# Expert rounds of any four experts, a re-ordered ring, a shorter routing chain and a last round in column blocks, in a two-layer encoder

## The chip, the cores and the metric

The kernel runs on one core of one Trainium2 chip. The metric is the device time of one execution in microseconds (us); it is measured several times and the median is taken. One further execution is profiled, and all rows below are of that one.

## The reference, cut to what matters

The input is 256 tokens of 1024 float32 values; everything is computed in float32, in two layers.

```python
for l in range(DEPTH):                      # DEPTH = 2
    h = rms_norm(x, attn_norm[l])
    mq, mkv, mkr, sq, sk, sv, dq, dk, dv = split(h @ w_in[l])
    o = concat([mla_mixer(...6 heads), swa_mixer(...6 heads), diff_mixer(...4 heads)])
    x = x + o @ w_out[l]
    x = x + hier_moe(rms_norm(x, ffn_norm[l]), ...)
return rms_norm(x, final_norm)

def hier_moe(t, ...):                       # 4 groups of 8 experts
    g_idx = argmax(t @ w_rg + b_rg)         # one group for each token
    e_in = (t @ w_re + b_re)[its group]
    top_val, top_idx = top_k(e_in, 2)       # two experts inside the group
    top_w = softmax(top_val) * softmax(g_logits)[g_idx]
    for every expert:                       # 1024 -> 256 -> 1024
        y += (silu(t @ w_gate) * (t @ w_up) * weight) @ w_down
```

The weights of the 32 experts are 100.7 MB in each layer, and all of them are read, since every expert has some token.

## The kernel before

**Memory.** All large weights pass through one ring in on-chip memory, `ring`, of ten buffers of 2 MB (`NBUF`, L77). In the first half of a layer the buffers hold other things: buffers 0 to 4 the input projection `w_in` and the small up-projections, 5 the rotated queries and later the transposed probabilities, 6 and 7 the output projection `w_out`, 8 the transposed normalised input `hT` and the low-rank rows, 9 temporaries, probabilities and the turned queries and keys of two head groups.

**The expert stream.** An expert round takes four experts. Its weights are six units of 2 MB: four of gate and up weights, two of down weights (columns 0 to 511, and 512 to 1023, of the output). A layer has 8 rounds (`NIT`), so 48 units (`NUNIT`), loaded in that order by SyncE's DMA queue (`pass_loads`, L482). The first ten units go into the buffers as attention gives them up: SyncE waits on the semaphore `freed_attn`, to which TensorE adds one at four points of a layer: at the first transpose of the last keys (`turn_qk(9)`), at the first matmul of the last quarter of the output projection, at the first router matmul, and after the last router matmul. Unit n goes to buffer n modulo 10. From unit 10 on, a load waits until TensorE has finished with the unit that held the buffer (`freed`).

**A round.** Tokens are gathered by a matmul with a 0/1 matrix `pick` (`gather`, L551), VectorE moves them out with a gain (`gather_out`, L1353), TensorE does gate and up (`gate_up`, L804), ScalarE and VectorE form the hidden values, TensorE transposes them and does the down projection (`project_down`, L818), ScalarE and VectorE copy the result out, and TensorE scatters it into four accumulating banks (`scatter`, L831). The accumulators start as x itself, by a matmul with the identity (`start_from_x`, L571). In a narrow round each of the four experts has 32 token slots and works in its own 32 columns of the array; in a wide round two experts share 64 slots and 64 columns, so that two matmuls stand side by side instead of four. Layer 1 has no wide round; layer 2 has three, at positions 1, 3 and 5 (`WIDE`, L35). Rounds are groups of four neighbouring experts (`QUAD`, L34), and shared slots can only be had by neighbouring pairs. If a bin (an expert or a pair) has more tokens than slots, the whole 48 units are loaded and worked on again (`npass`).

**The routing chain.** After the output projection, TensorE transposes x of token tile 0 (`turn_h`, L541), does its router matmuls (L768), two `start_from_x`, then transposes tile 1, does its router matmuls and a third `start_from_x`. ScalarE sums the squares of tile 0 (L884), VectorE those of tile 1 (L1076), between its move-out of the transposed rows (L1084) and the first step that reads the logits (L1264). GpSimd forms the two inverse norms (L1005, L1007). Some 25 small VectorE instructions follow, up to `member` (L1302 to L1307: which token uses which of the 38 bins), then the weights of the tokens (L1311 to L1330). TensorE counts ranks from `member` by five matmuls (L780 to L784), does the fourth `start_from_x`, and gathers the first round. VectorE makes `key` (L1359) and `pick` (L1334) from the ranks.

**Attention.** A loop over 20 softmax maps and 4 steps of drain (`t_`) keeps TensorE, VectorE and ScalarE in turn. The last two jobs of the input projection and the turning of the last keys lie inside it: `values_out(8)` and `values_out(9)` after step 0 and 8 (ScalarE), the rotation of these keys at steps 1 and 9 (`rope(l, 10 + tt, ...)`, L1092), job 9 spread over steps 3 to 8 (`FILL`), `turn_qk(9)` at step 10 (L633) and its move-out at step 11.

**The end.** VectorE and ScalarE copy the accumulators to x, sum squares, GpSimd forms the norms, VectorE multiplies by norm and gain (L1424), and two DMAs of 512 KB write the result.

## Time and profile before

| | us |
|---|---|
| median of 3 runs | 749.45 (748.84 to 753.34) |
| the profiled execution, its own time | 750.63 |
| span from its first to its last instruction | 748.8 |
| TensorE busy | 662.4 |
| VectorE busy | 203.5 |
| ScalarE busy | 131.3 |
| mean granted TensorE clock | 0.954 of full |

The profiled execution took 1.8 us more than its span; the medians are 1.2 us below it. In the tables PE is TensorE, PEld its weight loads, DVE VectorE, ACT ScalarE, POOL GpSimd and SP SyncE; L804 is line 804 of the kernel.

### The profile page before, as it was taken

What the parts mean: (1) busy time and instruction counts of PE and PEld (TensorE: products, weight loads), DVE (VectorE), ACT (ScalarE), POOL (GpSimd) and SP (SyncE); (2) the same over time, 40 slices, a digit from 0 to 9 for tenths busy, and PEclk for the clock granted to TensorE, in tenths of its full rate; (3) what the DMA queues carried; (4) which work ended last, traced back from release to release, by engine and by line L of the source; (5) the groups of instructions that cost most, each with busy time, mean ns of one, the idle gap of its engine ahead of it and who ended that gap; (6) DMA issues with size and microseconds to landing.
All of it is one profiled execution on the core that took longest, in us unless ns stands there. A gap on an engine that the chain in (4) does not pass through costs nothing.

```text
span 748.8 us, 9437 instructions
## 1 busy us (share of the span) xinstructions
PE 662.4 (88%) x3622; PEld 351.3 (47%) x3622; DVE 203.5 (27%) x671; ACT 131.3 (18%) x375; POOL 34.9 (5%) x79
## 2 busy tenths in 40 slices
PE   6999989979999877867799999899799999999964
PEld 4566545446444333323255665555554443444421
DVE  2042666153211101101120447633611111102103
ACT  1023464011000000000101235610020001001001
POOL 1040000000000000000001300000000000000001
PEclk9999988998999999799999999999899999999998
DMA  9920058357999999999995000845899999999992
GB/s 368 433 118 1 0 204 358 110 236 326 428 428 426 429 428 424 429 428 426 424 427 228 1 1 0 363 200 180 382 384 428 425 430 430 424 429 426 427 429 90
DMA packets 18047, 234.57 MB, mean 313 GB/s; under 512 B 2000, under 2 KB 2128, under 8 KB 2768
## 3 DMA queue, kind: packets, MB, share of 16 engines
q1 hardware_dynamic: 17856, 233.87, 74.3%
q8 instruction: 29, 0.48, 0.3%
q14 instruction: 18, 0.15, 0.1%
q10 hardware_dynamic: 144, 0.07, 0.0%
HBM read 232.89 MB, written 1.05 MB: 312 GB/s over the span
## 4 chain that ended last, share of the span: by engine, by line
PE 69%; DMA 22%; DVE 5%; ACT 1%; issue 1%; POOLq 1%; DVEq 0%; SPq 0%; ACTq 0%
DMA ring<-expert_units_dram 21%; PE banks L584 15%; PE banks L804 12%; PE banks L663 8%; PE banks L818 7%; PE banks L551 6%; PE banks L831 6%; PE banks L678 3%; PE banks L706 2%; PE banks L614 2%; PE banks L734 1%; PE banks L621 1%; PE banks L741 1%; PE banks L541 1%; PE banks L571 1%
## 5 line engine op out<-in xcount | busy, mean ns | idle before, releaser
L804 PE MATMUL banks<-ring,shared 128*32 128x512 f32 (+1 forms) x1024 | 144.4, 628 | 24.9 <-DMA ring<-expert_units_dram 24.4
L584 PE MATMUL banks<-ring 128*128 128x384 f32 (+2 forms) x320 | 116.6, 518 | 2.1 <-DVE ring L1092 2.1
L804 PEld LDWEIGHTS banks<-ring,shared 128*32 128x32 f32 (+1 forms) x1024 | 38.7, 118 | 116.1 <-issue 75.1
L818 PE MATMUL banks<-ring,shared 128*32 128x512 f32 (+1 forms) x512 | 71.5, 609 | 18.4 <-DMA ring<-expert_units_dram 9.8
L584 PEld LDWEIGHTS banks<-ring 128*128 128x128 f32 x320 | 60.1, 192 | 47.2 <-issue 24.6
L1393 DVE SCALAR_TENSOR_TENSOR shared<-shared,cc,banks 128x256 f32<-128x256 f32 x19 | 9.1, 480 | 166.9 <-ACT shared L983 166.9
L551 PEld LDWEIGHTS banks<-shared,x 128*128 128x128 f32 x320 | 40.9, 204 | 13.4 <-issue 11.9
L818 PEld LDWEIGHTS banks<-ring,shared 128*32 128x32 f32 (+1 forms) x512 | 19.5, 115 | 58.8 <-issue 38.6
L663 PE MATMUL banks<-ring,shared 128*128 128x512 f32 x96 | 46.7, 628 | 0.0
L983 ACT ACTIVATE shared<-banks,slot_rs 128x256 f32<-128x256 f32 x19 | 9.0, 475 | 193.5 <-PE banks L804 193.5
L1353 DVE TENSOR_TENSOR shared<-banks,cst 128x512 f32<-128x512 f32 x36 | 24.9, 692 | 63.8 <-PE banks L551 63.5
L551 PE MATMUL banks<-shared,x 128*128 128x128 f32 x320 | 42.2, 290 | 0.0
L551 PEld LDWEIGHTS banks<-ms,x 128*128 128x128 f32 x256 | 31.4, 199 | 11.0 <-issue 11.0
L831 PE MATMUL banks<-shared,ms 128*128 128x512 f32 x64 | 31.2, 610 | 3.2 <-DVE shared L1406 1.8
L551 PE MATMUL banks<-ms,x 128*128 128x128 f32 x256 | 33.0, 285 | 0.0
L944 ACT ACTIVATE ring<-banks,nmax 128x256 f32<-128x256 f32 x56 | 26.1, 473 | 31.6 <-DVE nmax L1183 31.4
L831 PE MATMUL banks<-shared 128*128 128x512 f32 x64 | 30.9, 606 | 0.0
L1092 DVE SCALAR_TENSOR_TENSOR ring<-banks,rs,cst 128x256 f32<-128x256 f32 (+4 forms) x48 | 15.8, 392 | 52.4 <-ACT ring L899 46.2
L663 PEld LDWEIGHTS banks<-ring,shared 128*128 128x128 f32 x96 | 18.4, 205 | 17.6 <-issue 17.6
L1005 POOL TENSOR_SCALAR rs<-ssq 128x1 f32<-128x1 f32 x10 | 3.0, 299 | 479.9 <-ACT shared L884 458.6
L988 ACT COPY shared<-banks 128x512 f32<-128x512 f32 x16 | 9.4, 586 | 90.7 <-PE banks L818 90.7
L1183 DVE TENSOR_REDUCE nmax<-banks 128x2 f32<-128x512 f32 x28 | 19.2, 686 | 21.0 <-PE banks L678 21.0
(187 smaller groups left out, 622.9 us busy)
## 6 DMA issues: line engine op xcount, KB each, us to landing
ring<-expert_units_dram SPq DMA_DIRECT2D x96, 2048.0 KB, 26.0
ring<-in_w_in_dram SPq DMA_DIRECT2D x16, 1040.0 KB, 25.1
ring<-in_w_out_dram SPq DMA_DIRECT2D x4, 2048.0 KB, 31.5
ring<-in_w_up_dram SPq DMA_DIRECT2D x2, 1632.0 KB, 30.1
cst<-const_dram SPq DMA_DIRECT2D x1, 1116.5 KB, 22.9
x<-in_x_dram SPq DMA_DIRECT2D x2, 512.0 KB, 4.4
out_dram<-ring SPq DMA_DIRECT2D x2, 512.0 KB, 2.7
g_fin<-in_final_norm_dram SPq DMA_DIRECT2D x1, 512.0 KB, 34.0
```

Source lines behind the costliest of these rows:

```text
L551: mm = pe.matmul(ps[:, bank, (k - k0) * P:(k - k0 + 1) * P], x[:, tt, k * P:(k + 1) * P], pick[n % 2][:, tt, :], start=(tt == 0), stop=(tt ...
L584: mm = pe.matmul(ps[:, bank, 0:w], hT[:, k, tt * P:(tt + 1) * P], win[:, k, c0:c0 + w], start=(k == 0), stop=(k == KD - 1))
L614: mm = pe.matmul(ps[:, bank, 0:288], lowT[:, c, tt * P:(tt + 1) * P], wq[:, c, half * 288:(half + 1) * 288], start=(c == 0), stop=(c == 2))
L663: mm = pe.matmul(ps[:, WOUT_BANKS[j], :], o_chunk(k)[:, j // 2 * P:(j // 2 + 1) * P], wout[:, k, j % 2 * 512:(j % 2 + 1) * 512], start=(k ...
L678: mm = pe.matmul(ps[:, m % 4, qt * T:(qt + 1) * T], MAPS[m][0](qt), MAPS[m][1], start=True, stop=True)
L804: mm = pe.matmul(ps[r0:r0 + w, gu_bank(l, i, j // 2), :].rearrange("p (w f) -> p w f", w=2), hTg[i % 2][:, k, r0:r0 + w], unit_gu(n)[:, k ...
L818: mm = pe.matmul(ps[r0:r0 + w, 4 + half, :], hidT[which][:, c, r0:r0 + w], unit_down(6 * i + 4 + half)[:, 2 * which + j, c, :], start=(whi ...
L831: mm = pe.matmul(ps[:, 2 * tt + half, :], pickT[i % 2][:, tt * P:(tt + 1) * P], y_sb[:, half, :], start=False, stop=False, skip_group_chec ...
L944: i = act.activation(prob[t_ % 4][:, qt, :], src, ACT.Exp, bias=nmax[:, t_, qt:qt + 1], accum_out=psum_[:, t_, qt:qt + 1])
L1092: return dve.scalar_tensor_tensor(out=out_, in0=src, scalar=rs[:, tt:tt + 1], in1=cs, op0=ALU.mult, op1=ALU.mult)
L1183: i = dve.tensor_reduce(nmax[:, t_, :], v, AX, ALU.max, negate=True)
L1353: dve.tensor_tensor(hTg[n % 2][:, k0:k0 + 4, :], ps[:, bank, :].rearrange("p (k s) -> p k s", k=4), lay(g_ffn, l)[:, k0:k0 + 4].unsqueeze( ...
```

## The change

1. Ring: units 5 to 9 go to buffers 9, 5, 6, 7, 8; attention releases buffers at five points instead of four, the second at the third matmul of the third quarter of the output projection, the third inside its last quarter.
2. Routing: both tiles' squares are summed by ScalarE; tile 1 is transposed ahead of the two `start_from_x`, the fourth `start_from_x` comes ahead of the wait for `member`; three rank matmuls instead of five; bins of neighbouring pairs are gone (34 bins instead of 38), only the one wide round has pair bins.
3. Rounds: any four experts; layer 2 has one wide round (experts 1, 7, 28, 30, at position 1) instead of three, and three rounds need their token weights copied together.
4. Last round of each layer: the down units are loaded, multiplied, copied and scattered in five column blocks (256, 256, 256, 128, 128).
5. Attention: the two key rotations one step earlier, job 9 in steps 3 to 7, `turn_qk(9)` at step 9.
6. End: squares and gains are taken from the accumulators directly, in halves, and four DMAs of 256 KB write the result, from ScalarE's and VectorE's halves.

```diff
+ROUNDS = (
+    tuple(tuple(range(4 * q, 4 * q + 4)) for q in (2, 0, 3, 1, 4, 7, 5, 6)),
+    ((8, 9, 10, 11), (1, 7, 28, 30), (12, 13, 14, 15), (3, 4, 5, 6), (16, 17, 18, 19), (0, 2, 29, 31), (20, 21, 22, 23), (24, 25, 26, 27)))
+WIDE = ((), (1,))
+NBIN = NE + 2
...
-BUF = [n % NBUF for n in range(NUNIT)]
+BUF = [(0, 1, 2, 3, 4, 9, 5, 6, 7, 8)[n % NBUF] for n in range(NUNIT)]
+BLOCKS = ((0, 0, 256), (0, 256, 512), (1, 0, 256), (1, 256, 384), (1, 384, 512))
+BLOCK_BANKS = (4, 5, 6, 7, 4)
...
-                        sp.wait_ge(s["freed_attn"], 4 * l + (1, 1, 1, 1, 1, 2, 3, 3, 4, 3)[BUF[n]])
+                        sp.wait_ge(s["freed_attn"], 5 * l + (1, 1, 1, 1, 1, 2, 3, 4, 5, 2)[BUF[n]])
...
-                    if j == 3 and k == 0:
+                    if (j, k) in ((2, 2), (3, 4)):
                         mm.then_inc(s["freed_attn"], 1)
...
-                FILL = {3: (0, 1), 4: (1, 2), 5: (2, 3), 6: (3, 5), 7: (5, 6), 8: (6, 8)}
+                FILL = {3: (0, 2), 4: (2, 3), 5: (3, 4), 6: (4, 6), 7: (6, 8)}
...
-                    if t_ == 10:
+                    if t_ == 9:
                         pe.wait_ge(s["rope_add"], 12 * l + 12)
                         turn_qk(9)
...
+                logits(0)
+                turn_h(l, 1, 1)
+                start_from_x(0, 0)
+                start_from_x(0, 1)
+                logits(1)
                 start_from_x(1, 0).then_inc(s["freed_attn"], 1)
+                start_from_x(1, 1)
                 pe.wait_ge(s["member_ready"], l + 1)
-                pe.matmul(ps[:, 5, 0:NBIN], tri, member[:, 0, :], start=True, stop=True)
-                pe.matmul(ps[:, 5, 64:64 + NBIN], ones, member[:, 0, :], start=True, stop=False)
-                pe.matmul(ps[:, 5, 64:64 + NBIN], tri, member[:, 1, :], start=False, stop=True)
-                pe.matmul(ps[:, 5, 128:128 + NBIN], ones, member[:, 0, :], start=True, stop=False)
-                pe.matmul(ps[:, 5, 128:128 + NBIN], ones, member[:, 1, :], start=False, stop=True).then_inc(s["rank_ps"], 1)
-                start_from_x(1, 1)
+                pe.matmul(ps[:, 5, 2 * NBIN:3 * NBIN], ones, member[:, 1, :], start=True, stop=False, skip_group_check=True)
+                pe.matmul(ps[:, 5, 0:2 * NBIN], tri, member[:, :, :], start=False, stop=False, skip_group_check=True)
+                pe.matmul(ps[:, 5, NBIN:3 * NBIN], ones, member[:, 0:1, :].broadcast_to([P, 2, NBIN]),
+                          start=False, stop=True, skip_group_check=True).then_inc(s["rank_ps"], 1)
...
+                        if i == NIT - 1:
+                            pe.wait_ge(s["hidTa_sb"], u + 1)
+                            down_block(0)
+                            down_block(1)
+                            pe.wait_ge(s["pickT_sb"], u + 1)
+                            for m in range(2, 5):
+                                scatter_block(u, m - 2)
+                                down_block(m)
+                            scatter_block(u, 3)
+                            scatter_block(u, 4)
+                            continue
...
-                square_rows(x[:, 0, :])
+                for tt in range(TT):
+                    act.wait_ge(s["x_mixed"], 4 * l + 2 * tt + 2)
+                    square_rows(tt)
+                    act.drain()
...
+            act.wait_ge(s["acc1_ready"], act.snap(passes) * NIT)
+            for tt in range(TT):
+                if tt == 1:
+                    act.wait_ge(s["fin_gain"], 1)
+                act.activation(junk, ps[:, 2 * tt + 1, :], ACT.Square, accum_out=fssq[:, 1, tt:tt + 1]).then_inc(s["fin_sq1"], 1)
+                act.drain()
+            act.wait_ge(s["fin_gain"], 2)
+            act.wait_ge(s["fin_rms"], 1)
+            for half in range(2):
+                act.activation(hTf[:, half * 512:(half + 1) * 512], x[:, 0, half * 512:(half + 1) * 512], ACT.Copy,
+                               scale=rs[:, 0:1]).then_inc(s["out_act"], 1)
...
-                    if t_ == 11:
+                    if t_ == 10:
                         dve.wait_ge(s["T_ps"], 10 * l + 10)
                         take_turned(dve, 9).then_inc(s["T_dve"], 1)
...
-                    if t_ in (1, 9):
+                    if t_ in (0, 8):
                         tt = t_ // 8
                         dve.wait_ge(s["v_sb"], 4 * l + 3 + tt)
                         rope(l, 10 + tt, tt, ps[:, 7, 0:256], 8, 32)
...
-                square_rows()
                 dve.wait_ge(s["logit_ps"], l + 1)
...
-                dve.drain()
-                dve.tensor_reduce(member[:, :, 0:4], experts[:, :, 0:8].rearrange("p t (q w) -> p t q w", w=2), AX, ALU.max)
-                dve.tensor_reduce(member[:, :, 4 + NE:NBIN], experts[:, :, 28:32].rearrange("p t (q w) -> p t q w", w=2), AX,
-                                  ALU.max).then_inc(s["member_ready"], 1)
+                if pairs:
+                    dve.drain()
+                for n, (a, b) in enumerate(pairs):
+                    i = dve.tensor_tensor(member[:, :, NE + n:NE + n + 1], member[:, :, a:a + 1], member[:, :, b:b + 1], ALU.max)
+                i.then_inc(s["member_ready"], 1)
...
+                mixed = [i for i in range(NIT) if (l, i) in MIXED]
+                if mixed:
+                    dve.drain()
+                for i in mixed:
+                    for n in (0, 2):
+                        a, b = ROUNDS[l][i][n:n + 2]
+                        if b // 4 == a // 4:
+                            dve.tensor_copy(comb[:, :, comb_at(l, i), n:n + 2],
+                                            comb[:, :, a // 4, a % 4:b % 4 + 1:b - a])
+                        else:
+                            for m, e in ((n, a), (n + 1, b)):
+                                dve.tensor_copy(comb[:, :, comb_at(l, i), m:m + 1], comb[:, :, e // 4, e % 4:e % 4 + 1])
```

In the last round VectorE copies blocks 0 and 1 out and ScalarE blocks 2, 3 and 4. At the end VectorE also multiplies the four accumulator halves by the gain and sums the squares of the two first halves while the last blocks are still to come; ScalarE sums those of the second halves; GpSimd adds the sums and forms both norms in one go.

## Rows read from the trace of the kernel before

**Rows 1.** The page, the chain that ended last, shares of the span by engine
```profile
PE 69%; DMA 22%; DVE 5%; ACT 1%; issue 1%; POOLq 1%; DVEq 0%; SPq 0%; ACTq 0%
```
**Rows 2.** Stretches: length, busy PE, PEld, DVE, ACT, POOL, clock, DMA share, GB/s
```profile
189.50:371.30 181.80, 149.92 (x1032) 66.03 (x1029) 23.82 (x66) 13.02 (x29) 0.00 (x0) 0.93 1.01 427
...
592.54:693.10 100.56, 98.55 (x600) 44.62 (x604) 15.26 (x45) 8.18 (x18) 0.00 (x0) 1.00 1.01 427
...
180.00:184.00 4.00, 4.00 (x44) 1.27 (x40) 0.17 (x1) 1.51 (x2) 0.00 (x0) 1.00 0.55 164
```
**Rows 3.** The chain in order of time: start, length, what; both layers' expert rounds
```profile
324.19 47.15 DMA ring<-expert_units_dram
...
536.25 4.09 PE banks L551 x32
...
541.19 7.07 PE banks L804 x64
...
562.49 13.88 PE banks L804 x64
...
693.13 36.67 DMA ring<-expert_units_dram
...
734.69 1.97 PE banks L818 x16
```
**Rows 4.** TensorE in order of time, layer 1, router matmuls to first gate
```profile
157.94 1.96 PE L571 MATMUL banks<-x,cst 128*128 128x512 f32 x4
...
161.13 1.98 PE L768 MATMUL banks<-cst,ring 128*128 128x36 f32 x16 [0.34 <-DVE ring L1084]
...
169.07 0.65 PE L780 MATMUL banks<-member,cst 128*128 128x38 f32 x2 [5.03 <-DVE member L1307]
...
171.22 2.05 PE L571 MATMUL banks<-x,cst 128*128 128x512 f32 x2
173.07 4.84 PE L551 MATMUL banks<-shared,x 128*128 128x128 f32 x32
...
178.77 7.07 PE L804 MATMUL banks<-ring,shared 128*32 128x512 f32 x64 [0.24 <-DVE shared L1353]
```
**Rows 5.** VectorE in order of time over the same stretch
```profile
161.59 1.21 DVE L1076 CUSTOM_DVE_ANT_0 shared<-x 128x1024 f32<-128x1024 f32 x1
...
164.04 0.35 DVE L1264 SCALAR_TENSOR_TENSOR gl<-banks,rs,cst 128x4 f32<-128x4 f32 x2 [1.23 <-POOL rs L1007]
...
168.78 0.17 DVE L1306 TENSOR_REDUCE member<-member 128x8 f32<-128x16 f32 x1
...
171.24 0.18 DVE L1330 COPY comb<-rs 128x8 f32<-128x8 f32 x1
...
171.94 0.49 DVE L1334 TENSOR_TENSOR shared<-cst,key 128x128 f32<-128x128 f32 x2
```
**Rows 6.** Stretches around the routing, same columns: idle, then the gather
```profile
163.90:169.07 5.17, 0.14 (x2) 0.00 (x1) 4.06 (x31) 0.87 (x5) 0.00 (x1) 0.62 0.97 415
...
173.28:178.77 5.49, 5.25 (x38) 5.01 (x38) 1.41 (x3) 0.00 (x0) 0.00 (x0) 0.81 0.84 355
```
**Rows 7.** TensorE in attention, layer 1: its two stalls for the keys
```profile
80.23 1.12 PE L584 MATMUL banks<-ring 128*128 128x512 f32 x2 [1.05 <-DVE ring L1092]
...
101.37 0.66 PE L633 MATMUL banks<-cst,ring 128*128 128x128 f32 x4 [1.52 <-POOL ring L1019]
```
**Rows 8.** The stretch of attention after these stalls, same columns
```profile
103.50:122.80 19.30, 19.24 (x93) 10.76 (x94) 9.90 (x31) 10.89 (x37) 0.00 (x0) 0.82 0.99 417
```
**Rows 9.** The chain in order of time: layer 1's last scatter
```profile
374.02 2.00 PE banks L831 x4
```
**Rows 10.** The input projection's loads of 1 MB each, as a stretch
```profile
6.00:26.00 20.00, 19.87 (x63) 12.66 (x64) 3.90 (x6) 1.15 (x2) 1.69 (x5) 1.00 1.01 426
```
**Rows 11.** VectorE and SyncE in order of time at the end
```profile
744.45 1.28 DVE L1424 SCALAR_TENSOR_TENSOR ring<-x,rs,g_fin 128x1024 f32<-128x1024 f32 x1 [0.78 <-POOL rs L1007]
...
743.69 2.40 SPq L523 DMA_DIRECT2D out_dram<-ring  x2
```

More of the change, by code:

```diff
@@ L172, in expert_units @@
         out[:, :, 4:6].reshape(L, NIT, 2, P, 4, 2, 512)[:, :, :, :, n] = d[:, :, e].transpose(0, 1, 4, 3, 2, 5)
+    last = out[:, NIT - 1, 4:6].reshape(L, 2, P, 8, 512).copy()
+    for half, a, b in BLOCKS:
+        out[:, NIT - 1, 4 + half, :, 8 * a:8 * b] = last[:, half, :, :, a:b].reshape(L, P, -1)
     return out.reshape(L * NIT, 6, P, UNIT)
```

235 lines of the change are left out of this document (159 added, 76 removed).

## The prediction

> **What bounds the kernel now.** I read four views in this order. The page's chain [rows 1] puts TensorE on 69% of the path and the expert DMA on 22%; read alone it says that TensorE's work is the price. The stretches [rows 2] say otherwise: from 189.5 to 371.3 us (layer 1) the DMA share is 1.01 at 427 GB/s, and so it is from 592.5 to 693.1 us in layer 2. The chain in order of time [rows 3] shows how both can be: in layer 1 TensorE waits for units (47.15 us in one piece), in layer 2, with its three wide rounds, it is just as slow as the stream and so stands in the chain until 693 us, where a DMA piece of 36.67 us takes over. So an expert half lasts as long as its stream. Its first ten units are in the ring before the first gate matmul, and the queue then runs dry: DMA share 0.55 from 180 to 184 us [rows 2]. It starts again when that gate frees the first buffer. From first gate to last unit it is 371.34 - 178.77 = 192.6 us in layer 1 [rows 3, 4] and 734.69 - 541.19 = 193.5 us in layer 2 [rows 3], for 38 units each. The time is therefore: when the first gate starts, plus a stream that no edit shortens, plus a tail after the last unit, twice, plus the end. Last I read each engine around the routing and the tail [rows 4 to 9, 11].
>
> **The change part by part.** Sums are against the profiled execution (750.63 us, 1.8 over its span).
>
> *Ring order and earlier release: 0.* Units 5 to 9 land sooner, but they are not waited for: the queue runs dry before the first gate in any case [rows 2], and unit 10 waits for the gate. Its cover is the routing chain; if the gate came over 4 us earlier than now, the old order would begin to bind. Below nothing: later frees of buffers 6 and 7 for w_out, hidden behind w_in in the queue.
>
> *Routing, layer 1.* Moving tile 1's transposes ahead of two start_from_x takes their 1.96 us (1.8 between starts) off the way to VectorE [rows 4]; afterwards the two stand beside VectorE's move-out. VectorE's sum of squares (1.21 us) [rows 5] goes to ScalarE, which then has it done while TensorE transposes. Now the last router matmul is out at 163.1 (161.13 + 1.98) and the logits are read at 164.04, after the norm. Afterwards the transposes start at 158.1, the start_from_x end at 160.8, the router matmuls 1.75 later, so logits are read at about 162.6: 1.4 us earlier. Then `member` loses its reductions (168.78 on, 0.35 us). Ranks: ten matmul records in 2.15 us (169.07 to 171.22) become six, 1.3 us; the fourth start_from_x (2.05) is off the path. But VectorE's weight work ends only at 171.42 [rows 5], so the 0.85 of the ranks count for nothing: the way is VectorE's. Pick is ready at 171.94 + 0.49 = 172.4, but TensorE gets to the gather only at 173.07. Afterwards it waits there, so the gather starts 0.65 + 0.35, and some 0.15 for key in one step instead of two, earlier relative to the logits: 1.15. With the 1.4 it is 2.6 us.
>
> Against this stands the clock. TensorE is idle for 5.03 us before the ranks, and the granted clock is 0.62 in that stretch and 0.81 in the gather's [rows 6], that is half speed (1.2 GHz) and then full (2.4). Ranks and start_from_x, 4.2 us of matmuls without a gap just ahead of the gather, preceded the rise. Afterwards there are 1.3 us of ranks, a gap of some 2 us, and the gather: it should run mostly at half. It takes 4.84 now [rows 4], about 3.5 at full (32 records at 0.11, the rate of the router's 16 in 1.98 less some 0.2 of pipeline [rows 4]) and 6.9 at half. I take 6.2, so 1.4 is given back. Net for layer 1: 1.2 us, bounds 0.5 (all at half) to 3.9 (all at full).
>
> The Trainium skill's page "TensorE: Matmul & The Clock Gate", section "What's actually happening", says that the throttled state is the default and that activity releases it; it speaks against moving filler work out of such a gap. By that rule the gather is slow, as I take it; without it the sum would be 5 us better over both layers. The trace agrees as far as it goes: the clock rose only after the ranks and start_from_x.
>
> *Routing, layer 2.* The same 1.4 us at the logits. `member` saves nothing (two small maxima for two reductions), and eight small copies for the three mixed rounds follow the weights: eight steps at 0.08 to 0.18 us (0.18 is the copy of the norm) [rows 5] plus a drain, 0.9 us. That eats the 0.65 and 0.15: the gather starts where it stood, relative to the logits. Minus 1.9 for its clock (4.09 now [rows 3], 6.0 then). Net -0.5 us, bounds -1.4 to +2.0.
>
> *Rounds of any four experts: 0, bounds 0 to 1.* A wide round's gate takes 13.88 us instead of 7.07 [rows 3]; its down, half as many matmuls, gains half of that: 10 us in all. Two of them go, and none of it counts, since the stream was at 427 GB/s beside them [rows 2]. Layer 2's stream took 0.9 us more than layer 1's; I take 0.5 of it.
>
> *Attention, both layers.* TensorE waits 1.05 us for the first rotation and 1.52 us for the second [rows 7]. The first wait goes, and the two records behind it, 1.12 us, may take their 0.86 (eight times 0.11): 1.3 us. The second I count at nothing: VectorE works without a break there, and what it does earlier delays its next maxima; bounds 0 and 1.5. What becomes late instead is VectorE's second maximum, by 0.9 us, covered by TensorE's four score jobs. Clock: after these stalls it is 0.82 over 19.3 us [rows 8], so 6.9 us at half, 3.5 us lost; whether the shorter stall spares that I can't tell, and take 0 with +-3 over both layers. Sum 1.3 each, 2.6.
>
> *Last round in blocks.* Now: last unit, 1.97 of down, 0.66 of copy, 2.00 of scatter: 4.7 us after the landing (374.02 + 2.00 less 371.34; the 1.97 is layer 2's) [rows 3, 9]. Afterwards the last block has 128 columns: its down is four steps of 0.11 plus 0.2, about 0.65, the copy 0.3, its scatter 0.45. But TensorE works its list in order: the scatter of block 2 (256 columns, 0.86 us) stands ahead of the last down, and that of block 3 (0.45, partly beside the copy) ahead of the last scatter. 0.86 + 0.65 + 0.45 + 0.45 + 0.1 = 2.5 us. Gain 2.2 each, 4.4 in both; bounds 1 (the blocks' waits add up) to 3.5 (the earlier scatters fit in before the landing). The next layer's first weights, 1 MB at 426 GB/s [rows 10], land 2.5 us after the last unit; they are needed after 4.
>
> Smaller DMAs: the projection loads of 1 MB each ran at 426 GB/s [rows 10], so 1 MB blocks cost nothing; 0.5 MB ones I price at 0.05 us each. The Trainium skill's page "DMA: Bandwidth & Descriptors", section "Anatomy of one DMA", gives a fixed 2.0 us for each DMA; by that, three more DMAs in each layer would cost an estimated 12 us and the change would gain nothing. The row of 426 GB/s over eight such loads speaks against it: queued loads overlap that cost.
>
> *The end.* The last scatter ends 4.65 us after 734.69, at 739.3; VectorE's last product starts at 744.45, waits for the second norm, and takes 1.28 [rows 11]; the DMA behind it goes out at about 745.8, and the span ends at 748.8: 5.1, 1.3 and 3.0 us. Afterwards: VectorE's gains, copies and sums of squares are 0.65 to 0.7 each (half of the 1.28); six of them start at the first half's end, some 3 us before the last scatter ends, and reach 1.1 past it; one gain more, 1.8; ScalarE's second square starts only then, 2.7; a norm took 1.23 from squares to its use (the wait of L1264) [rows 5], with the add 1.5: 4.2 for the 5.1. Two halves of 0.6 for the 1.28. The last DMA is half as long: 0.25 MB at 426 GB/s, 0.6 less; a fourth issue costs 0.1 to 0.3 of it. Gain 1.5, bounds 0 and 3.
>
> Sum: 1.3 + 1.2 + 2.2 (layer 1) + 1.3 - 0.5 + 0.5 + 2.2 (layer 2) + 1.5 = 9.7 us. The profiled run goes to 740.9; the median of the runs, 1.2 below that execution, from 749.45 to 739.7.
>
> **The rivals.**
> *TensorE is the bound of layer 2.* The chain says so [rows 1, 3]; two wide rounds less would give 2 x 10 = 20 us more: 719. Against it: the full stream beside all of it [rows 2]. 3%.
> *The clock stays or comes back in time* in both gathers (+5) and after the attention stalls (+3): 731 to 734. For it: each fall has its stall, and some stalls shrink. Against: the gap ahead of the gather is still two gaps. 15%.
> *The gate does not come sooner and the tail does not shrink*: clock falls of 3 us more in attention, gathers at half throughout, blocks that wait on each other, an end worth nothing: 745, the same within 1%. What speaks for it is that each of these is a few microseconds with an in-order list behind it. 25%.
> *Each further DMA is waited out by itself.* The result's DMA takes 3.0 us with 1.2 of data in it, so 1.8 besides; three more in each layer, exposed, are 11 us: 751. Against: [rows 10]. 3%. The Trainium skill's page on DMA, by its fixed cost, says that it goes this way.
> *A second pass (slower).* Without the pair bins of neighbours, every expert outside 1, 7, 28, 30 has 32 slots, and the pairs 64. If one bin overflows, the 48 units run again: about 235 us more (38 units took 182 us [rows 2], so 4.9 each), 975. Counting the reference's routing on these inputs in layer 2 gives 42, 35 and 43 tokens to experts 1, 7 and 30, at most 28 to any outside the four, and 63 and 51 different tokens in the two pairs: all fit, one with a margin of one token. It decides at a 65th. 2%; all other ways to over 757 together 2%.
>
> **How the numbers follow.** The forecast has the remaining 50%. A change of this kernel can be told from none if it is over 1%, 7.5 us: the line is 742.0. Below it lie 46 of the 50, the 18 of the two fast rivals and 2 of the 25: 0.66. Within 1%: 4, 23 and 3, 0.30. Slower: 0.04. The range: the bounds of routing, attention, tail and end, not all on one side, make about -6 and +6; it takes in the third rival's 745 and most of the second's: 733 to 747.
>
> **What would show it.** After the change: the first gate about 2.5 us earlier in layer 1, and in layer 2, measured from its own start, 1 us earlier; gate to last unit still 192 to 193.5 us in both; from last landing to last scatter 2.5 us; gathers of 5 to 7 us with a clock near 0.5; layer 2 with DMA waits in each round as layer 1 has. It is wrong if gate to last unit changes by over 1.5 us, if the gathers run in 3.5, or if the tail stays over 4.

## Result and the profile after

The changed kernel takes 754.08 us (median of 11 runs, 753.16 to 757.26), the kernel before 749.6 beside it; the ratio is 1.0075, 95% interval 1.0057 to 1.0094. The forecast was 739.7 with a range of 733 to 747: it missed the sign. The profiled execution after took 754.02 us, with a span of 752.14, against 750.63 and 748.8.

The stages are cut at: first attention score, the move-out of the last attention output (the router begins), first gate matmul, last unit landed, then in layer 1 the first input projection of layer 2, in layer 2 the end. First the windows of the kernel after, a row for each stage (window, length, busy time of each engine, clock, DMA share, GB/s):

```profile
75.79:144.78 68.99, 61.41 (x296) 35.54 (x295) 38.33 (x132) 30.64 (x107) 3.29 (x4) 0.98 0.48 193
144.78:174.58 29.80, 23.23 (x116) 16.71 (x117) 14.27 (x62) 3.17 (x9) 1.50 (x4) 0.89 0.66 260
174.58:367.45 192.87, 159.68 (x1141) 71.91 (x1142) 25.74 (x73) 16.43 (x33) 0.00 (x0) 0.93 0.99 419
367.45:375.51 8.06, 7.95 (x84) 5.53 (x83) 3.16 (x8) 3.20 (x7) 0.16 (x1) 1.00 1.02 426
...
440.52:516.20 75.68, 68.60 (x297) 40.01 (x295) 38.23 (x133) 31.02 (x107) 3.30 (x4) 0.86 0.43 176
516.20:546.65 30.45, 23.22 (x116) 16.70 (x117) 15.16 (x72) 3.17 (x9) 1.50 (x4) 0.89 0.64 253
546.65:740.14 193.49, 166.00 (x1172) 75.30 (x1176) 27.45 (x83) 17.27 (x35) 0.00 (x0) 0.97 0.98 413
740.14:752.10 11.96, 3.15 (x44) 2.18 (x36) 5.86 (x12) 3.24 (x8) 1.09 (x3) 0.73 0.24 89
```

And the same stages of the kernel before:

```profile
75.73:147.59 71.86, 66.03 (x296) 38.55 (x295) 38.38 (x133) 30.81 (x107) 3.30 (x4) 0.90 0.41 164
147.59:178.77 31.18, 24.76 (x120) 17.50 (x121) 15.90 (x67) 2.02 (x7) 1.50 (x4) 0.84 0.72 297
178.77:371.35 192.58, 160.67 (x1126) 71.80 (x1126) 26.04 (x75) 16.43 (x33) 0.00 (x0) 0.94 0.99 419
371.35:378.21 6.86, 5.87 (x37) 3.13 (x38) 2.69 (x5) 2.81 (x5) 0.16 (x1) 1.00 1.01 426
...
443.22:510.56 67.34, 61.51 (x297) 36.41 (x295) 38.37 (x133) 30.55 (x107) 3.30 (x4) 0.97 0.44 176
510.56:541.19 30.63, 24.21 (x120) 16.95 (x121) 15.82 (x67) 2.02 (x7) 1.50 (x4) 0.89 0.73 301
541.19:734.69 193.50, 180.83 (x1132) 82.19 (x1132) 28.83 (x87) 17.86 (x36) 0.00 (x0) 0.99 0.98 413
734.69:748.80 14.11, 3.91 (x20) 1.09 (x20) 5.18 (x6) 2.81 (x5) 2.50 (x4) 0.76 0.18 74
```

Gate to last unit is unchanged in both layers (192.87 and 193.49 against 192.58 and 193.50), routing is 1.4 and 0.2 us shorter, the last stretch 2.15 us shorter. Two stages lost. From layer 1's last unit to layer 2's first input projection it is 8.06 us for 6.86. The large loss is layer 2's attention: 75.68 us for 67.34, at a mean clock of 0.86 for 0.97. At two clock levels, full and half, that is 2 x (1 - 0.86) x 75.68 = 21 us at half against 4. Layer 1's attention got shorter in this execution, at 0.98 for 0.90. So the profile says: clock falls, one layer up and one down. It does not yet say that the change makes them.

TensorE's timeline of the kernel after shows one long wait, in both layers the same (in brackets the idle time before the group and who ended it). In layer 2 the clock fell during it, 21.8 us behind the first score; in layer 1 it did not:

```profile
98.89 0.66 PE L672 MATMUL banks<-cst,ring 128*128 128x128 f32 x4 [3.26 <-POOL ring L1128]
...
457.99 1.13 PE L717 MATMUL banks<-ring 64*128 64x256 f32 x8
459.05 1.31 PE L745 MATMUL banks<-cst,ring 128*128 128x128 f32 x8
463.62 1.11 PE L672 MATMUL banks<-cst,ring 128*128 128x128 f32 x4 [3.26 <-POOL ring L1128]
464.67 1.98 PE L773 MATMUL banks<-ring,shared 128*64 128x256 f32 x8
466.57 2.08 PE L717 MATMUL banks<-ring 64*128 64x256 f32 x8
```

L672 is `turn_qk(9)`. The two stalls of before, 1.05 and 1.52 us [rows 7], have become one of 3.26 us. The value product behind it (L773, x8) takes 1.98 us in layer 2 and 1.08 in layer 1 (99.47 in the same view), at half and at full clock: what a stall costs depends also on whether the clock falls with it.

### The profile page after: what moved, and what is told of

Its sections match the earlier page's. It is cut to its first block, busy times and chain, and to the rows that moved or that the text cites. A ratio compares the mean times of both kernels' runs of the same rounds, so it can differ in the third digit from the quotient of the medians.

```text
span 752.1 us, 9686 instructions
## 1 busy us (share of the span) xinstructions
PE 648.0 (86%) x3730; PEld 347.6 (46%) x3730; DVE 200.6 (27%) x674; ACT 134.2 (18%) x383; POOL 33.5 (4%) x78
## 3 DMA queue, kind: packets, MB, share of 16 engines
HBM read 232.88 MB, written 1.05 MB: 311 GB/s over the span
## 4 chain that ended last, share of the span: by engine, by line
PE 63%; DMA 29%; DVE 4%; issue 1%; ACT 1%; DVEq 1%; POOL 0%; POOLq 0%; ACTq 0%; SPq 0%
DMA ring<-expert_units_dram 28%; PE banks L623 15%; PE banks L844 9%; PE banks L702 8%; PE banks L590 6%; PE banks L858 4%; PE banks L908 4%; PE banks L717 4%; PE banks L745 2%; PE banks L773 2%; PE banks L653 2%; PE banks L660 1%; PE banks L580 1%; PE banks L780 1%; DVE shared L1485 1%
## 5 line engine op out<-in xcount | busy, mean ns | idle before, releaser
L844 PE MATMUL banks<-ring,shared 128*32 128x512 f32 (+1 forms) x1024 | 137.1, 650 | 37.5 <-DMA ring<-expert_units_dram 37.0
L844 PEld LDWEIGHTS banks<-ring,shared 128*32 128x32 f32 (+1 forms) x1024 | 33.5, 116 | 125.5 <-issue 64.5
L858 PE MATMUL banks<-ring,shared 128*32 128x512 f32 (+1 forms) x448 | 55.9, 597 | 22.5 <-DMA ring<-expert_units_dram 15.2
L590 PEld LDWEIGHTS banks<-shared,x 128*128 128x128 f32 x320 | 43.2, 215 | 18.7 <-issue 13.0
L590 PE MATMUL banks<-shared,x 128*128 128x128 f32 x320 | 45.1, 302 | 5.5 <-DVE shared L1464 5.5
L858 PEld LDWEIGHTS banks<-ring,shared 128*32 128x32 f32 (+1 forms) x448 | 14.5, 111 | 54.6 <-issue 25.1
L590 PEld LDWEIGHTS banks<-ms,x 128*128 128x128 f32 x256 | 31.2, 198 | 10.4 <-issue 10.4
L590 PE MATMUL banks<-ms,x 128*128 128x128 f32 x256 | 32.8, 284 | 0.0
L908 PE MATMUL banks<-shared,ms 128*128 128x512 f32 x48 | 23.2, 606 | 0.0
L1080 ACT COPY shared<-banks 128x512 f32<-128x512 f32 (+1 forms) x16 | 8.7, 546 | 76.5 <-PE banks L858 73.8
L745 PEld LDWEIGHTS banks<-cst,ring 128*128 128x128 f32 x128 | 15.9, 153 | 12.0 <-issue 11.6
```

Source lines behind the costliest of these rows:

```text
L590: mm = pe.matmul(ps[:, bank, (k - k0) * P:(k - k0 + 1) * P], x[:, tt, k * P:(k + 1) * P], pick[n % 2][:, tt, :], start=(tt == 0), stop=(tt ...
L745: t = pe.transpose(ps[:, 4 + n_ % 2, kt * T + qt * P:kt * T + (qt + 1) * P], prob[unit_buf(n_)][:, qt, kt * P:(kt + 1) * P], ident)
L844: mm = pe.matmul(ps[r0:r0 + w, gu_bank(l, i, j // 2), :].rearrange("p (w f) -> p w f", w=2), hTg[i % 2][:, k, r0:r0 + w], unit_gu(n)[:, k ...
L858: mm = pe.matmul(ps[r0:r0 + w, 4 + half, :], hidT[which][:, c, r0:r0 + w], unit_down(6 * i + 4 + half)[:, 2 * which + j, c, :], start=(whi ...
L908: mm = pe.matmul(ps[:, 2 * tt + half, :], pickT[i % 2][:, tt * P:(tt + 1) * P], y_sb[:, half, :], start=False, stop=False, skip_group_chec ...
```

## The experiments

Each is timed in five rounds against the kernel before on the same chip; its ratio is to that kernel, with its 95% interval. The kernel before itself ranged from 743.1 to 753.5 us in these rounds, and not all kernels ran on one chip, so medians of two experiments that differ by under 3 us are weak evidence, and the ratios count. Stages are those of one profiled execution each.

**The keys.** keys_back undoes the five edits of attention:

```diff
-                FILL = {3: (0, 2), 4: (2, 3), 5: (3, 4), 6: (4, 6), 7: (6, 8)}
+                FILL = {3: (0, 1), 4: (1, 2), 5: (2, 3), 6: (3, 5), 7: (5, 6), 8: (6, 8)}
-                    if t_ == 9:
+                    if t_ == 10:
...
-                    if t_ in (0, 8):
+                    if t_ in (1, 9):
```

(the last is the rotation; also `values_out(8)` goes back behind step 0 and the move-out of `turn_qk(9)` to step 11).

> The changed kernel with the five key-rotation edits in attention undone, all else kept. Theory A (the keys' turn, moved to step 9, makes TensorE wait 3.3 us in one piece ahead of a value product and two score jobs, and its clock falls behind that): attention of layer 2 goes from 75.7 us back to about 67 to 68, layer 1 stays within 69 to 72, the whole at 745 to 747 us. Theory B (the clock falls in attention by chance, whatever the order): layer 2's attention varies, the whole stays at 752 to 755. Theory C (the blocks of the last round cost it): 752 to 754.

749.28 us, 0.9994 [0.9969, 1.0020]: 5 us better than the change, though not the 745 to 747 of Theory A. B and C are out. turn_at_10 undoes one of the five alone, `turn_qk(9)` at step 10 and its move-out at step 11:

```diff
-                    if t_ == 9:
+                    if t_ == 10:
                         pe.wait_ge(s["rope_add"], 12 * l + 12)
                         turn_qk(9)
```

> The changed kernel with only TensorE's turn of the last keys and VectorE's move-out of them put back to steps 10 and 11; the rotations stay early. Theory A, if the wait's place in TensorE's list is what counts: no wait of over 2 us, 745 to 747 us, or better than all key edits undone by up to 2 us, since the first wait of 1.05 us stays away. If the rotations' place in VectorE's list is what counts: still 753 to 755. Theory B: 752 to 755.

748.47, 0.9995 [0.9973, 1.0017]. The loss of the five edits is in this one, as far as the intervals can tell; the turn and its move-out were not separated. Its timeline of the same place:

```profile
464.41 1.08 PE L773 MATMUL banks<-ring,shared 128*64 128x256 f32 x8 [0.83 <-issue]
465.43 1.14 PE L717 MATMUL banks<-ring 64*128 64x256 f32 x8
466.49 0.66 PE L745 MATMUL banks<-cst,ring 128*128 128x128 f32 x4
466.99 0.60 PE L672 MATMUL banks<-cst,ring 128*128 128x128 f32 x4
```

The value product, two maps' scores and four transposes now stand ahead of L672, and the addition is there when TensorE comes to it: no wait. keys_moved_alone puts the five edits on the kernel before and nothing else:

> The kernel before with only the five key-rotation edits made. Theory A: slower than before by 3 to 6 us, 752.5 to 756, with a wait of 3.3 us at the keys' turn in both layers. Theory B: 748 to 751. My prediction on record would give 747.

754.44, 1.0099 [1.0062, 1.0137], as Theory A said. The loss comes alone as well as with the rest.

**Wait or clock?** key_wait_filled keeps the change's order and puts work that nobody reads into the wait, so that the wait's length stays:

```diff
                     if t_ == 9:
+                        pe.wait_ge(*turned(l, 5))
+                        for _ in range(22):
+                            pe.transpose(ps[:, 5, 0:P], ident, ident)
                         pe.wait_ge(s["rope_add"], 12 * l + 12)
```

> The changed kernel, with 22 transposes of the identity into a bank that nobody reads (2.4 us at full clock, no result of the kernel uses them) put into TensorE's list ahead of the wait for the last keys at step 9. The wait for GpSimd is still there, only the clock is held up. If the changed kernel is slow in attention by its clock: half-speed time in attention of layer 2 falls from 20.5 us to 0 to 10 and the whole is at 749 to 751 us. If it is the wait itself: unchanged, 753 to 755.

748.4, 1.0000 [0.9967, 1.0033]. TensorE's timeline shows the fillers (L760) and L672 behind them:

```profile
459.15 1.31 PE L745 MATMUL banks<-cst,ring 128*128 128x128 f32 x8
461.25 2.62 PE L760 MATMUL banks<-cst 128*128 128x128 f32 x22 [0.79 <-DVE ring L1311]
463.73 0.66 PE L672 MATMUL banks<-cst,ring 128*128 128x128 f32 x4
464.31 1.08 PE L776 MATMUL banks<-ring,shared 128*64 128x256 f32 x8
```

L672 starts 463.73 - 459.15 = 4.58 us behind the start of the transposes of L745, and without fillers 463.62 - 459.05 = 4.57 us: it is as late, and yet the loss of the change is gone (754.08 and 748.4; by the ratios 5.6 us, with an uncertainty of some 4). So what the fillers change is the clock. The Trainium skill's page "TensorE: Matmul & The Clock Gate", section "What's actually happening", says that the throttled state is the default and that activity releases it; the trace agrees, since the value product behind the filled wait takes 1.08 us in both layers.

That does not make the wait itself free. VectorE takes a reciprocal (L1317, in key_wait_filled L1320, in the kernel before L1202) for each of the 20 softmax maps. In layer 1 the stretch from the 9th to the 11th of them holds the wait. In order: the kernel after, key_wait_filled, turn_at_10, the kernel before.

```profile
99.06:105.32 6.26, 4.04 (x32) 2.67 (x33) 4.03 (x20) 3.76 (x13) 0.00 (x0) 1.00 0.82 298
...
98.45:104.70 6.25, 4.03 (x32) 2.67 (x33) 4.02 (x20) 3.76 (x13) 0.00 (x0) 1.00 0.85 304
...
98.91:103.24 4.33, 1.62 (x14) 1.13 (x13) 4.02 (x21) 4.14 (x15) 0.00 (x0) 1.00 0.70 235
...
98.75:103.97 5.22, 2.64 (x22) 1.77 (x20) 4.91 (x23) 4.24 (x15) 0.73 (x1) 0.97 0.27 63
```

At full clock in the first three, the early turn makes VectorE's stretch 1.9 us longer (6.26 and 6.25 for 4.33), with fillers or without: VectorE does the same 4.02 us of work and stands idle for the rest. The delay lasts to the end of attention: with 3.4 us at half clock the stage took 68.99 us (layer 1 of the change) against 66.94 to 67.70 in the stages with the turn at step 10, and with 6.8 us it took 71.17 in both layers of key_wait_filled against 68.46 to 69.02. So the loss has two parts, a delay of 1.9 us in each layer and the clock, and key_wait_filled wins back by the clock what it loses by the delay: 13.6 us at half over both attentions, for 20.5 in turn_at_10 and 23.9 in the change. The split is read from single executions, not timed.

**The gaps of the routing chain.** route_filled is turn_at_10 with dummy transposes in the two gaps:

```diff
                 start_from_x(1, 1)
+                for _ in range(28):
+                    pe.transpose(ps[:, 6, 0:P], ident, ident)
                 pe.wait_ge(s["member_ready"], l + 1)
...
+                for _ in range(24):
+                    pe.transpose(ps[:, 6, 0:P], ident, ident)
```

> The kernel turn_at_10 with 28 such transposes ahead of the wait for the members and 24 between the ranks and the first gather. By the prediction's clock term (gather at half speed because its filler work was moved away) both first gathers take 3.5 to 4 us instead of 5.9, the gates come 2 us earlier in each layer, and the whole is 4 us faster than turn_at_10: about 744.5. If the stream does not follow the gate (rival): 748 to 749.

745.33, 0.9974 [0.9949, 0.9999], for 748.47 and 0.9995 without them: 3 us by the medians, 1.6 by the ratios. First the two waits and the gather (L590) after the change, then the same places filled:

```profile
164.40 0.41 PE L822 MATMUL banks<-member,cst 128*128 128x34 f32 x2 [2.97 <-DVE member L1417]
...
167.84 5.88 PE L590 MATMUL banks<-shared,x 128*128 128x128 f32 x32 [2.56 <-DVE shared L1464]
```

```profile
161.46 3.22 PE L821 MATMUL banks<-cst 128*128 128x128 f32 x28
164.60 0.41 PE L823 MATMUL banks<-member,cst 128*128 128x34 f32 x2
...
165.32 2.79 PE L828 MATMUL banks<-cst 128*128 128x128 f32 x24
168.03 3.84 PE L590 MATMUL banks<-shared,x 128*128 128x128 f32 x32
```

The gather takes 3.84 for 5.88 us and the stage up to the gate 27.76 for 30.1, at clock 1.00 for 0.89. before_filled does it to the kernel before (44 transposes ahead of the ranks):

> The kernel before, with 44 dummy transposes in TensorE's gap ahead of the ranks (5.03 us of waiting for member in layer 1). Theory A: the gain of route_filled is that of the clock alone and needs nothing of the change: ranks, start_from_x and gather run at full clock, the gather takes 3.4 to 3.6 instead of 4.84 us in layer 1, ranks and start_from_x some 1 to 2 us less, so layer 1 gains 2 to 3 us, layer 2 1 to 2, in all 3 to 5: about 745 to 746.5, ratio 0.994 to 0.996. Theory B: the path there is VectorE's (weights ready at 171.42, pick at 172.4), so only the gather's own 1.3 us counts in layer 1 and 0.5 in layer 2: ratio 0.997 to 0.998. Theory C: the stream of units or a later fall of the clock takes it back: ratio 1.000.

748.06, 0.9971 [0.9947, 0.9996]. In its layer 1 no filler stood between the ranks and the gather: 1.04 us of idle time was left there, the gather took 5.30, and the stage came to 30.95 for 31.18; in layer 2 to 29.33 for 30.63. The ratio is B's, and A fails in its 3.4 to 3.6 us for layer 1's gather; but B's reason isn't right either, since layer 1's gather stayed slow and the gain that the profile shows is that of layer 2. The interval, from nothing to 4 us, holds A's ratio of 0.996 too.

**Rounds.** three_wide gives turn_at_10 the old rounds of layer 2:

> The kernel turn_at_10 with layer 2's rounds of neighbours and its three wide rounds back (pair bins counted as two to a wide round). The prediction's step (the stream hides the wide rounds): gate to last unit of layer 2 stays within 192 to 194 us and the whole within 1 us of turn_at_10, 747.5 to 749.5. If TensorE bounds layer 2: slower by 10 to 20 us. If the wide rounds' steady work keeps the clock up for the last round: faster by up to 1 us.

747.88, 0.9998 [0.9974, 1.0022]. The same time as turn_at_10: two wide rounds more or less are hidden, as forecast. filled_three_wide does it to route_filled:

> route_filled with the kernel before's rounds in layer 2 (three wide ones, pairs of neighbours). Theory A: a wide round is hidden beside the stream, so route_filled's time, ratio 0.997. Theory B: more of TensorE's work beside the stream leaves fewer gaps and so less half clock at the tail of layer 2 (three_wide had 3.4 us of half clock between gate and last scatter, turn_at_10 10.2, no_blocks 17.1); and the three mixed rounds' copies go from VectorE's chain ahead of the gather: 1 to 2 us faster than route_filled, ratio about 0.995. Theory C: the wide rounds slow layer 2 now that the gate comes sooner: ratio over 0.999.

745.19, 0.9937 [0.9911, 0.9963], within 0.2 us of route_filled in the median; the ratios differ more, since the kernel before came out differently beside them. I read no gain of the rounds from it. Against three_wide only the fillers differ: they are worth 2.7 us by the medians and 4.6 by the ratios.

**The last round in blocks.** no_blocks is the changed kernel with units 46 and 47 whole again:

> The changed kernel with the last round's two down units whole again, loaded, multiplied, copied and scattered as before. If the blocks gain 1.6 us in layer 2 and lose 1.2 in layer 1 as the one trace shows: 754 to 755, no measurable difference from the changed kernel. If they are worth the 2.2 each of the prediction: 758. Theory C: 750 or less.

752.89, 1.0047 [1.0021, 1.0072]: not slower, rather faster than with them, between the 754 and the 750 of the expectation. The same was tried on turn_at_10 and on route_filled.

> The changed kernel with turn_qk(9) one step later and with the last round as in the kernel before: routing chain, ring order and rounds of the change alone. turn_at_10 measured 0.9995 [0.9973, 1.0017]. Theory A (blocks and halved end worth 1.3 + 1.3 + 0.7 at equal clock): 2 to 3.5 us slower than turn_at_10, ratio 1.002 to 1.004. Theory B (at the clock that layer 1's tail really has they give nothing there): 0 to 1.5 us slower, ratio 0.9995 to 1.0015. Theory C (blocks are a loss): ratio under 0.999.

> route_filled with the last round of each layer as in the kernel before (units 46 and 47 whole, one down after the other). Theory A: the five blocks are worth something only as far as TensorE is at full clock in the last round. In profiles so far last landing to last scatter was 3.15 to 3.18 us with blocks at full clock and 4.39 to 4.66 without, so 1.3 to 1.5 us in each layer, and the end in halves some 0.7: this kernel should be 2 to 3.5 us slower than route_filled, ratio about 1.000 to 1.002. Theory B: the blocks are a loss by themselves (the tail of layer 1 was 5.86, 5.94 and 5.64 us in three profiles with them, against 4.66 before): this kernel would be 0 to 2 us faster than route_filled, ratio 0.994 to 0.997.

746.42, 0.9967 [0.9941, 0.9994], and 744.81, 0.9941 [0.9915, 0.9966]. Three times the kernel without blocks has a ratio lower by 0.002 to 0.003, each time with intervals that overlap. Theory A is out in both of these; the ratios are those of g_no_blocks' Theory B and turn_at_10_no_blocks' Theory C, by which the blocks are a loss. last_round_filled asked whether a held clock would bring the blocks' gain out, with 22 transposes ahead of each gate unit of the last round:

> The kernel turn_at_10 with 22 such transposes ahead of each of the four waits for gate units in the last round of each layer, so that TensorE is busy while it waits for the DMA. Theory D (the blocks make the last round's end TensorE's, from unit 45 on, and at half clock that costs 2.5 us in layer 1): last landing to last scatter goes from 5.6 to 3.2 us in layer 1, stays at 3.2 in layer 2, the whole 2 us faster: 746.5. If the last round's end goes by the DMA alone: unchanged, 748.5, or slower if the transposes delay the gate.

751.18, 1.0056 [1.0029, 1.0084]. It doesn't answer the question: the fillers stand in the in-order list themselves, and the time from last landing to last scatter went to 9.47 and 6.19 us, although no half clock stood in the last 15 us of either layer's rounds. blocks_alone then puts the blocks on the kernel before, and the pair filled_wide_again and filled_wide_no_blocks compares them on one chip.

> The kernel before with the last round of each layer in the five blocks and nothing else. Theory A (the predicted mechanism at the size that the profiles show, 1.3 to 1.5 us in each layer at equal clock): 1.5 to 3 us faster than before, ratio 0.996 to 0.998. Theory B (prediction as it stood, 2.2 in each): ratio 0.994. Theory C (the three timed pairs: a loss of 2 us, from more and shorter work of TensorE with waits between in the last round, at half clock): ratio 1.002 to 1.004, and a last-landing-to-last-scatter time of over 5 us in at least one layer.

> The kernel of filled_three_wide once more (0.9937 [0.9911, 0.9963]), as the partner on one chip of the next kernel: ratio 0.992 to 0.996.

> filled_three_wide with the last rounds undone. Theory A (blocks gain 1.3 to 1.5 us in a layer whose last round has the clock; with the gaps filled that is layer 1): 1.5 to 3 us slower than its partner, ratio about 0.996. Theory C (blocks cost 2 us): 2 us faster than its partner, ratio about 0.991. Theory D (nothing either way): within 1 us of its partner.

750.45, 1.0006 [0.9980, 1.0032] for the blocks alone; 745.28, 0.9948 [0.9929, 0.9967] with and 742.46, 0.9921 [0.9895, 0.9946] without in the pair. The median of the blocks alone lies in none of its three ranges, the pair fits Theory C. So the blocks give nothing, or take 2 to 3 us. But the profile of blocks_alone shows that they do in their place what was promised. The end of its chain of waits, layer 2 (L856 is the down projection of a block, L874 its scatter; the last block landed at 736.38):

```profile
731.09 1.93 PE banks L856 x32
733.03 1.06 PE banks L874 x4
...
737.78 0.57 PE banks L856 x16
738.36 1.11 PE banks L874 x8
```

From the landing to the last scatter it is 738.36 + 1.11 - 736.38 = 3.1 us, in both layers, where it was 4.7 before. Gate to last scatter is 195.58 and 195.65 us, for 197.2 and 198.1 in the kernel before. The 4 us so gained are gone again in layer 2's attention, 71.65 for 67.34 us, and in the routing stages, which are 0.2 and 0.55 longer. In the pair the same two stretches are 195.52 and 198.43 with blocks for 196.94 and 198.53 without: with half clock in the last round of layer 2 in both, nothing is left of the gain there. Here are two stretches of that attention, 20 to 40 and 40 to 60 us behind its first score: the two kernels of the pair, first with blocks, then without.

```profile
455.93:475.93 20.00, 16.42 (x82) 9.31 (x84) 12.54 (x50) 11.94 (x41) 0.73 (x1) 0.83 0.77 314
475.93:495.93 20.00, 18.28 (x81) 11.39 (x82) 9.51 (x30) 7.49 (x25) 0.00 (x0) 0.83 0.50 212
```

```profile
458.28:478.28 20.00, 16.42 (x103) 9.62 (x103) 14.45 (x56) 13.49 (x48) 0.73 (x1) 1.00 0.77 314
478.28:498.28 20.00, 18.14 (x76) 10.47 (x75) 9.38 (x27) 5.71 (x20) 0.00 (x0) 0.91 0.51 215
```

No instruction differs; TensorE was busy for 16.42 us of the first stretch in both and had 82 matmuls done in the one and 103 in the other. In the profiles up to here layer 2's attention had 3.4 us at half clock in 5 of 7 kernels without blocks, and 6.8 to 20.5 in 9 of 10 with them, one execution of each. The falls also stood elsewhere: at 28 and 48 us behind the first score with blocks in the filled kernels, at 47 alone without.

**Does it matter when layer 2 begins?** The blocks bring it forward by some 1.5 us. late_start_blocks is filled_wide_again with nothing but a delay:

```diff
                 for tt in range(TT):
                     turn_h(l, 0, tt)
+                for _ in range(15 * l):
+                    pe.transpose(ps[:, 6, 0:P], ident, ident)
```

> filled_wide_again (745.28, half clock in layer 2's attention 13.7 us) with 15 dummy transposes (15 x 0.115 = 1.7 us) ahead of layer 2's input projection, where TensorE then works without a break to the scores. Theory T (where the falls stand in attention is set by when layer 2 starts): they come to where they stand without the blocks, 3.4 instead of 13.7 us at half, 4.5 us back for 1.7 of delay, 742.5 us. Theory N (chance): 1.7 us slower, 747.

741.65, 0.9909 [0.9881, 0.9937]: 3.6 us *faster* than its partner by the medians, 2.9 by the ratios, for 1.64 us of added work (last scatter to layer 2's first input projection 3.68 for 2.04 us). The partner ran on another chip, but filled_three_wide is the same kernel on this one: 743.26 to 746.4 us against 741.4 to 743.43 here. The same two stretches of its attention:

```profile
457.48:477.48 20.00, 16.43 (x103) 9.62 (x103) 14.44 (x56) 13.49 (x48) 0.72 (x1) 1.00 0.77 314
477.48:497.48 20.00, 18.28 (x77) 10.78 (x76) 9.37 (x27) 5.76 (x20) 0.01 (x1) 0.91 0.54 220
```

The first is that of the kernel without blocks to a hundredth, the second nearly so: one fall, 46 us behind the first score, and 67.03 us for 71.61. The other two:

> filled_wide_no_blocks (742.46, 3.4 us at half in layer 2's attention) with the same 15 transposes. Theory T: the falls come to where they stand with the blocks, 10 to 14 us at half, 3 to 4.5 us lost beside the 1.7: 747 to 748.5 us. Theory N: 744.2.

743.61, 0.9936 [0.9909, 0.9963]: 1.15 us slower than its partner, as Theory N had it and not T with 4.5 to 6. Its profile has 6.8 us at half for 3.4 and 68.46 us for 67.18: the one fall became longer, but stayed where it was, 45 us behind the first score.

> The changed kernel (754.08; 20.5 us at half in layer 2's attention) with the same 15 transposes. Theory T: the falls move, and as 20.5 is the most of all profiles it can hardly get worse: 10 us or less at half, 4 us or more back, 751.5 us or less. Theory N: 755.8.

753.44, 1.0043 [1.0012, 1.0075]: 0.6 us faster than the change in spite of the 1.7 (1.0 us without its two longest runs, 759.62 and 761.24), between the two theories. The profiled execution is the longest of them and isn't read. So T foretold one of the three and failed in one; in the last two the delay changed the time by 1.15 and -0.6 us for its length of 1.64. That a delay can bring time back is shown once; that it is the start of the layer which sets the falls is not shown.

## Why the prediction was wrong

*Attention, forecast -2.6, measured +5 to +7: this step failed.* "The first wait goes" held. The error is in "The second I count at nothing", with bounds of 0 and 1.5 us below. I had read the 1.52 us as VectorE's pace, and priced an earlier `turn_qk(9)` by what it lets VectorE do. I did not ask what stood ahead of it in TensorE's list at step 10 and no longer does at step 9: a value product (1.08), the scores of two maps (1.14) and four transposes (0.66; the rows of turn_at_10), 2.9 us of work that had covered most of the rotation's way through VectorE and GpSimd. Moved ahead of them, the instruction waits 3.26 us for the addition, and they wait behind it. Where a wait moves forward past work, that work comes off its cover; the sum of the rows was there to be made. What it costs has two parts. Those jobs feed VectorE, so its stretch around the wait came to 6.26 us for 5.22 before and 4.33 with the turn back at step 10; over the whole attention of layer 1 the change needs 68.99 us for the 67.34 of layer 2 before, both with 3.4 us at half clock: 1.65 us longer, where the forecast had it 1.3 shorter. The rest is the clock: 23.9 us at half over both attentions for 17.1 before (the share below full clock of the stage rows, at two levels). Of the 5.5 us that the two attentions lost in the profiles, some 3.3 are then the wait's and some 2.2 the clock's, an estimate from these rows. My +-3 took in the clock; for it I had looked at the stalls that shrank and not at one that grows.

*Ring order, stream, rounds: forecast 0, 0.5 and 0, held but for the 0.5.* Gate to last unit moved by 0.3 and 0.0 us; the 0.5 of the stream in layer 2 is not there. The three wide rounds weren't the cause of the 0.9 us that layer 2's stream had over layer 1's either: keys_moved_alone has all three, and its stream took 192.2 us. three_wide and turn_at_10 agree within 0.6 us. The ring order was not run alone.

*Routing: forecast -1.2 and +0.5, measured -1.4 and -0.2 in the stages.* The gathers took 5.88 and 5.87 us for the 6.2 and 6.0 taken, mostly at half clock as said, and the waits ahead of ranks and gather are the two gaps (2.97 and 2.56). The rival with the full-speed gather was real, but only with fillers in the gaps (3.84).

*Last round in blocks: forecast -2.2 in each layer, nothing or worse in the timed runs: this failed too.* Two terms. First the size: 1.6 for 2.2 at full clock (tail 3.1, not 2.5), as the whole last round is one chain of TensorE from the last gate unit on, and the last landing no longer decides anything. That is why it is 5.9 us in layer 1 of the changed kernel, where the chain began at half clock (L844 is the gate, 3.64 us for the 1.92 of layer 2):

```profile
357.48 3.64 PE banks L844 x16
361.12 3.06 PE banks L590 x16
...
364.94 1.93 PE banks L879 x32
...
372.21 1.11 PE banks L897 x8
```

The tail without blocks isn't safe from it either: 4.7 us at full clock, 5.9 to 7.2 in the five kernels without blocks that had 2.6 to 4.2 us of half clock in the last 15 us of layer 2's rounds. Second, what was saved was given back in layer 2's attention, in the profiles of blocks_alone and of the pair. late_start_blocks says that this can hang on when the layer begins, its two companions don't bear it out; the cause is open, and so is the sign of the blocks in another surrounding.

*The end, forecast -1.5, came to -0.7.* From last scatter to the end it is 9.53 us before, 8.85 after, and 8.17 in every kernel with the halved end but without blocks: 1.36 for the 1.5 forecast, less what the blocks cost it. With them VectorE's first half starts only 3.3 us before the last scatter ends, and its last product is late. The chain of the kernel after, in time:

```profile
744.14 0.61 DVE x L1559
...
744.78 0.60 ACT shared L1095
...
747.17 0.72 ACT ring L1100
```

*Together.* All parts but the turn of the keys and the blocks (turn_at_10_no_blocks) measure 0.9967, -2.5 us (interval -4.4 to -0.5), for a forecast of 0.7 + 0.5 + 1.5 = 2.7. Blocks, by the pairs, 0 to +2 or 3 for -4.4; keys +5 to +7 for -2.6. With values from inside these ranges, -2.5 + 1 + 6 = +4.5, the measured difference; the ranges are wide enough that this is no proof. The nearest rival in number was 751, with DMAs waited out one by one, and its mechanism fell; the late gate with a tail that doesn't shrink had 745. "Each further DMA is waited out" fell: the last landing came 9.95 and 10.0 us after unit 45's in the changed kernel, and 9.76 to 9.79 in both layers of no_blocks, 0.2 us for three more DMAs; the Trainium skill's page "DMA: Bandwidth & Descriptors", section "Anatomy of one DMA", gives a fixed cost of 2.0 us for a DMA issued by GpSimd's path, and these are SyncE's; the measured 0.2 us for three goes against carrying that figure over to queued loads. None of my rivals was slower for the reason that the change is, a longer wait in an in-order list in attention, although the 25% one names such a list.

## What to carry to other kernels

Before moving a waiting instruction forward in an engine's list, add up the work that it is moved past: that was the cover of its wait, and it now stands behind it. Price an idle piece of TensorE twice: by how much later it feeds the engines behind it (1.9 us in each layer here, at full clock) and by the half clock that may follow. Filling it with work that nobody reads touches the second part alone; it brought 754.08 to 748.4 in attention and 748.47 to 745.33 in the routing gaps, and it cost time where the list behind the fillers was the bound (last_round_filled, 751.18). A gain of under 2 us early in the program can come with other clock falls later, and take them or leave them from one surrounding to the next, so such edits are judged in two or three surroundings; the fastest kernels here were late_start_blocks (741.65) and filled_wide_no_blocks (742.46), 0.9909 and 0.9921 of the kernel before, and neither follows from a single edit's verdict.

## What was unexpected of the hardware

A delay of 1.64 us made a kernel some 3 us faster (745.28 to 741.65), and its profile has 10 us less at half clock in a stage that starts 65 us later; the same delay did not help two other kernels (742.46 to 743.61, 754.08 to 753.44). Attention with the turn at step 10 took 66.9 to 71.7 us in the profiles of layer 2, with 3.4 to 13.7 us at half clock; with the turn at step 9 one wait of 3.26 us met a fall in layer 2 and none in layer 1 of the same execution. The Trainium skill's page "TensorE: Matmul & The Clock Gate", section "What's actually happening", says that the activity monitor runs freely and does not restart with a kernel, so that the moment of a change varies; the traces agree in that the same stalls meet a fall or don't (28 and 48 us behind the first score, or 46 alone). What decides it was not found.
